# Nine row slots instead of thirteen, and k and v weights kept in SBUF from one token block to the next

## The edit

`rows` has 9 slots instead of 13. Part of the room, 16 KB of each partition, is a new buffer `kept_w` of two pieces. The k weights that part 0 loads stay in it and serve part 1 too; the v weights that part 0 loads stay in `spread_c` and serve part 1; later the v weights of layer 1 (part 2) are loaded into `kept_w` and serve part 3. So the loads of k and v for part 1 and of v for part 3 are gone, six pieces in all. With that, v and qi are projected one after the other instead of as one wide block, and in part 1 q and k as well. The early weights have five rotating slots (four of `wring`, one in `rows`) once the first nine pieces have been given out, up to the third `wq` block; a new piece takes the slot that was given out the longest ago. `spread_c` is cleared after part 1's v projection. The groups in which TensorE uses up v rows, and VectorE u rows, are as before.

```diff
--- before.py
+++ after.py
@@ -1,4 +1,6 @@
 from contextlib import ExitStack
+
+import collections
 
 import numpy as np
 
@@ -21,7 +23,7 @@
 RING = 4
 WSLOTS = 4
 FIRST_WSLOTS = 9
-SLOTS = 13
+SLOTS = 9
 HB, YB = 4, 6
 CONV_BANK, PV_BANK = 6, 4
 PARTS = 4
@@ -139,8 +141,17 @@
             job(*n)
 
     def project(p):
-        for name in ("cacg", "vqi", "ki", "qk"):
+        both("cacg", p)
+        if p == 2:
+            block("v", p)
+        job("v", p)
+        for name in ("qi", "ki"):
             both(name, p)
+        if p == 1:
+            both("q", p)
+            job("k", p)
+        else:
+            both("qk", p)
 
     for p in range(PARTS):
         l, t = divmod(p, 2)
@@ -246,10 +257,19 @@
     uses = [(n, h) for n in blocks for h in range(pieces(n))]
     use_at = {u: i for i, u in enumerate(uses)}
 
-    n_first = use_at[(("wq", 0, 0), 0)]
+
+
+    n_first = use_at[(("wq", 0, 2), 0)]
+    KEPT = {("k", 0): WSLOTS + 1, ("v", 0): WSLOTS + 3, ("v", 2): WSLOTS + 1}
     slot_of, use_before, held = [], [], {}
-    for i in range(len(uses)):
-        slot = i % FIRST_WSLOTS if i < n_first else (i - n_first) % WSLOTS
+    order = collections.deque(range(FIRST_WSLOTS))
+    for i, (name, h) in enumerate(uses):
+        if name in KEPT:
+            slot = KEPT[name] + h
+        else:
+            slot = next(s for s in order if s < (WSLOTS if i >= n_first else WSLOTS + 1 if i >= FIRST_WSLOTS else FIRST_WSLOTS))
+        order.remove(slot)
+        order.append(slot)
         slot_of.append(slot)
         use_before.append(held.get(slot))
         held[slot] = i
@@ -267,6 +287,7 @@
         xs = sb("xs", [P, 2, D])
         rows = sb("rows", [P, SLOTS, D])
         wring = sb("wring", [P, WSLOTS, 4 * 512])
+        kept_w = sb("kept_w", [P, 2, 4 * 512])
         g1 = sb("g1", [P, D])
         g2 = sb("g2", [P, D])
         ln_gb = sb("ln_gb", [P, 2, CW])
@@ -434,11 +455,13 @@
 
         def weight_slot(slot):
 
+
             if slot < WSLOTS:
                 return wring[:, slot, :]
+            if slot == WSLOTS:
+                return rows[:, 6:8, :].rearrange("p s n -> p (s n)")
             if slot < WSLOTS + 3:
-                at = 6 + 2 * (slot - WSLOTS)
-                return rows[:, at:at + 2, :].rearrange("p s n -> p (s n)")
+                return kept_w[:, slot - WSLOTS - 1, :]
             half = spread_c[:, 2 * (slot - WSLOTS - 3):2 * (slot - WSLOTS - 3) + 2, :, :]
             return half.rearrange("p g a c -> p (g a c)")
 
@@ -467,6 +490,8 @@
 
         def wait_slot_free(eng, n):
 
+            if 6 <= n < 8:
+                wait_weight_used(eng, max(i for i, s in enumerate(slot_of) if s == WSLOTS))
             if n >= SLOTS:
                 p, i = divmod(n - SLOTS, 2 * P)
                 if i < P:
@@ -541,7 +566,9 @@
                     small_loads(sp, 1)
                     ln_loads(sp, 1)
                     done_small = True
-                if use_before[i] is not None:
+                if name == ("v", 2):
+                    wait_full(sp, ("k", 1))
+                elif use_before[i] is not None:
                     wait_weight_used(sp, use_before[i])
                 if name[0] == "ki":
                     w = weight_slot(slot)[:, 0:KT * (DH + NI)].rearrange("p (k n) -> p k n", k=KT)
@@ -694,18 +721,21 @@
                         if between:
                             between.pop(0)()
 
-            def proj(name, lhs):
-
-                w = piece(name, 0)
+            def proj(name, lhs, kept=None):
+
+                w = piece(name, 0) if kept is None else kept_piece(kept, 0)
                 b, o = open_job(*name)
                 for h in range(2):
                     if h:
-                        w = piece(name, 1)
+                        w = piece(name, 1) if kept is None else kept_piece(kept, 1)
                     for j in range(4):
                         ins = pe.matmul(o, lhs[:, 4 * h + j, :], w[:, j, :], start=h + j == 0, stop=4 * h + j == 7)
-                    if h == 0:
+                    if h == 0 and kept is None:
                         ins.then_inc(piece_used, 1)
                 ins.then_inc(full[b], 1)
+
+            def kept_piece(name, h):
+                return weight_slot(slot_of[use_at[(name, h)]]).rearrange("p (k n) -> p k n", k=4)
 
             def proj_turned(block, name, rhs):
 
@@ -861,11 +891,19 @@
             def project(p):
 
                 proj_turned_wide(("cacg", p), hT, rhs_ready=(hT_ready, 2 * (p + 1)))
-                proj_wide(("vqi", p), hT)
+                proj(("v", p), hT, kept=None if p == 2 else ("v", p - 1))
+                proj(("qi", p), hT)
                 conv(p, 0)
                 key_index(p)
                 conv(p, 1)
-                proj_wide(("qk", p), hT, [lambda n=n: conv(p, n) for n in (2, 3, 4)])
+                if p == 1:
+                    proj(("q", p), hT)
+                    conv(p, 2)
+                    conv(p, 3)
+                    proj(("k", p), hT, kept=("k", 0))
+                    conv(p, 4)
+                else:
+                    proj_wide(("qk", p), hT, [lambda n=n: conv(p, n) for n in (2, 3, 4)])
                 conv(p, 5)
 
             def first(p):
@@ -1647,12 +1685,6 @@
                                  ALU.mult, ALU.add)
                     give(ins, name)
                     dve.sem_inc(h2T_ready, 1)
-                    for i in range(n_first - FIRST_WSLOTS, n_first):
-                        if slot_of[i] >= WSLOTS + 3:
-                            wait_weight_used(dve, i)
-                    seq_(dve.memset(spread_c[:, :, :, :].rearrange("p g a c -> p (g a c)"), 0.0))
-                if p == 0:
-                    wait_full(dve, ("h2T", 0, 1))
                     norm_h(1)
                 for blk in range(4):
                     choose(p, blk)
@@ -1665,6 +1697,8 @@
                         dots_to(0, FIRST_DOTS[blk])
                 if p == 0:
                     qk_norms(1)
+                    wait_full(dve, ("v", 1))
+                    seq_(dve.memset(spread_c[:, :, :, :].rearrange("p g a c -> p (g a c)"), 0.0))
                 finish_choice(p)
 
             def coefficients(p):
```

## The program it belongs to

```python
for l in range(DEPTH):                                   # 2 layers
    mod = (c_act @ w_ada[l] + b_ada[l])[:, None, :]
    sh1, sc1, g1, sh2, sc2, g2 = jnp.split(mod, 6, axis=-1)
    h = rms_norm(x) * (1.0 + sc1) + sh1
    proj = h @ w_in[l]
    q, k, v, qi, ki, wi, cu = jnp.split(proj, offs, axis=-1)   # q, k, v, qi: 512 columns each; cu: 1024
    ...                                                  # norms, rope, keys selected by an indexer
    attn = dsa_attention(q, k, v, qi, ki, wi).reshape(B, T, ATTN_WIDTH)
    conv = conformer_conv(cu, ...)
    mixed = jnp.concatenate([rms_norm(attn, ...), rms_norm(conv, ...)], axis=-1)
    x = x + g1 * (mixed @ w_out[l])
    h2 = rms_norm(x) * (1.0 + sc2) + sh2
    # peer_ffn, for each token and each of 8 heads:
    #   s1, s2 = top 16 of q1 @ keys1, of q2 @ keys2;  e, g = 16 best pairs and their softmax
    #   act = gelu(h2 . peer_u[e]);   y = sum over heads and pairs of g * act * peer_v[e]
    x = x + g2 * peer_ffn(h2, ...)
```

## The kernel as it stood

| | before |
|---|---|
| median of 3 | 1793.94 us |
| profiled execution | 1795.21 us, span 1793.4 us |
| busy: TensorE, VectorE, ScalarE, GpSimd | 57%, 60%, 15%, 57% of the span |
| moved by DMA | 696.14 MB, mean 388 GB/s |
| of it gathers (software queue) | 537.19 MB |
| of it weights and the rest (hardware queue) | 157.63 MB |
| mean granted clock of TensorE | 0.778 of full |

### Its profile

One profiled execution on the slowest core, in us unless ns is written; L12 is line 12 of the kernel. 1 busy time (PEld: TensorE's weight loads), 2 busy tenths in 40 slices (PEclk: granted clock), 3 DMA queues, 4 the chain that ended last, 5 costly groups with the idle time before them and its releaser, 6 DMA issues.

```text
span 1793.4 us, 20694 instructions
## 1 busy us (share of the span) xinstructions
PE 1016.4 (57%) x7409; PEld 606.8 (34%) x7409; DVE 1080.7 (60%) x2937; ACT 273.7 (15%) x753; POOL 1018.4 (57%) x1130
## 2 busy tenths in 40 slices
PE   5988886007896579640689548830578730004554
PEld 4667665003363256520236216620225400000111
DVE  1756899896248086848614836689721979992000
ACT  3221244002100024400110012610111000000000
POOL 2710536676554464536655675467665677776774
PEclk9989998557898679855789879975789965556888
DMA  9955999999999999999999999999999999999998
GB/s 351 379 187 197 410 405 357 410 410 409 391 409 408 404 409 396 388 409 409 409 358 408 409 409 405 409 394 410 409 384 409 382 410 410 409 410 409 409 409 329
DMA packets 199448, 696.14 MB, mean 388 GB/s; under 512 B 23974, under 2 KB 23990, under 8 KB 199346
## 3 DMA queue, kind: packets, MB, share of 16 engines
q0 software_dynamic: 147776, 537.19, 75.6%
q1 hardware_dynamic: 51570, 157.63, 22.9%
HBM read 693.70 MB, written 1.05 MB: 387 GB/s over the span
## 4 chain that ended last, share of the span: by engine, by line
DMA 44%; PE 23%; DVE 13%; POOL 12%; issue 6%; ACT 1%; SPq 0%; DVEq 0%; ACTq 0%; POOLq 0%
DMA rows<-in_peer_v,v_at 22%; DMA rows<-in_peer_u,u_at 19%; PE ps L805 8%; POOL rows L606 7%; POOL rows L614 6%; DVE rows L1331 5%; PE ps L760 4%; PE ps L732 3%; DMA wring<-in_w_in 2%; PE ps L705 2%; DMA spread_c<-in_w_ada 1%; PE ps L748 1%; PE ps L645 1%; PE ps L687 1%; ACT hT L1069 1%
## 5 line engine op out<-in xcount | busy, mean ns | idle before, releaser
L606 POOL DMA_INDIRECT rows<-in_peer_u,u_at x512 | 483.5, 944 | 407.0 <-DVE dots L1331 225.6
L1331 DVE CUSTOM_DVE_ANT_0 rows<-rows,ps 128x1024 f32<-128x1024 f32 x512 | 612.5, 1220 | 116.4 <-DMA rows<-in_peer_u,u_at 102.2
L614 POOL DMA_INDIRECT rows<-in_peer_v,v_at x512 | 488.7, 954 | 304.8 <-PE ps L805 180.0
L805 PE MATMUL ps<-rows,spread_c 128*32 128x512 f32 x2048 | 323.3, 759 | 210.6 <-DMA rows<-in_peer_v,v_at 210.5
L645 PE MATMUL ps<-ident,coef 128*128 128x128 f32 x4 | 1.9, 475 | 411.6 <-DVE coef L1674 411.6
L805 PEld LDWEIGHTS ps<-rows,spread_c 128*32 128x32 f32 x2048 | 70.7, 124 | 405.3 <-issue 403.1
L760 PEld LDWEIGHTS ps<-hT,wring 128*128 128x128 f32 x1248 | 149.4, 201 | 25.3 <-issue 23.3
L760 PE MATMUL ps<-hT,wring 128*128 128x128 f32 x1248 | 154.6, 286 | 1.2 <-ACTq L1073 1.2
L732 PE MATMUL ps<-wring,hT 128*128 128x512 f32 x288 | 138.1, 624 | 15.9 <-DMA wring<-in_w_in 10.1
L645 PEld LDWEIGHTS ps<-ident,coef 128*128 128x128 f32 x4 | 0.7, 182 | 413.5 <-DVE coef L1674 413.5
L1103 ACT ACTIVATE diag_eq<-ident,cwT 128x128 f32<-128x128 f32 x372 | 111.6, 387 | 35.4 <-PE ps L786 34.2
(11 more groups left out here) (220 smaller groups left out, 1144.6 us busy)
## 6 DMA issues: line engine op xcount, KB each, us to landing
wring<-in_w_in SPq DMA_DIRECT2D x43, 1024.0 KB, 15.8
wring<-in_w_ada SPq DMA_DIRECT2D x37, 1024.0 KB, 10.9
wring<-in_peer_wq SPq DMA_DIRECT2D x32, 1024.0 KB, 9.8
wring<-in_w_out SPq DMA_DIRECT2D x13, 1024.0 KB, 17.8
rows<-in_peer_u,u_at POOLq DMA_INDIRECT x512, 14.9
rows<-in_peer_v,v_at POOLq DMA_INDIRECT x512, 9.8
rows<-in_w_ada SPq DMA_DIRECT2D x6, 1024.0 KB, 16.3
spread_c<-in_w_ada SPq DMA_DIRECT2D x5, 1024.0 KB, 10.8
```

Source lines behind the costliest of these rows:

```text
L606: pool.indirect_dma_start(row(n), None, u_rows, bass.IndirectOffsetOnAxis(ap=u_at[:, p % 2, k:k + 1], axis=0)).then_inc(row_landed[n % SLO ...
L614: pool.indirect_dma_start(row(n), None, v_rows, bass.IndirectOffsetOnAxis(ap=v_at[:, p % 2, tok:tok + 1], axis=0)).then_inc(row_landed[n % ...
L805: ins = pe.matmul(ps[32 * g:32 * g + 32, YB + q, :], spread_c[:, g, a, :], row(n)[:, q * 512:q * 512 + 512], start=a == 0, stop=a == 31)
L1331: dve.tensor_tensor_reduce(out=row(n), in0=row(n), in1=h2_shown, scale=1.0, scalar=0.0, op0=ALU.mult, op1=ALU.add, accum_out=dots[:, k:k + ...
```

## Expected

DMA was taken to bound the kernel from about 180 us, at 409 GB/s plus its idle time. 1794 us less 14 us of gains plus 24 us of losses gave 1804 us, range 1784 to 1822 us.

## On the chip

The edit cost 7.0% of the run time.

The changed kernel takes 1917.62 us (median of 9 runs, 1913.57 to 1926.34) against 1792.36 us of the kernel before (median of 10 in the same comparison): the ratio is 1.0702, 95% interval 1.0681 to 1.0723. It is 125 us slower. 1804 us had been forecast, with 1784 to 1822 us as the range.

A forecast was written before the change was run, and what follows sets the result against it.

The forecast's parts named there:

- What bounds the kernel: From about 180 us to the end: DMA bounds, time being bytes over 409 GB/s plus the time in which DMA idles.
- The rival that the prediction named as the strongest: Whole kernel: stalls stay covered by weights under way and saved bytes count in full, 1783 us; chance of faster 0.26.
- The bytes saved: k and v weights of part 1, v of part 3: six pieces, 6.3 MB less, worth 15.4 us at 409 GB/s.
- The places: Gains by place: part 1's four pieces 5 of their 10 us, part 3's two 5 us, the start perhaps 4 us.
- TensorE's wait for the peer_wq weights: At the start: the oldest-first slot order shortens the 5.50 us wait by perhaps 4 us; five slots may take some back.
- The loss: Four fewer rows in flight, 2.1 MB or 5.1 us of cover at each stall of the consumers: 24 us lost.
- VectorE's stalls: Near 300 us, at the norms (740, 1170 us) and last scores (1400 us): 2 to 3 us each, about 9 us.
- The stalls that were priced: Output projections at 460 to 480, 900 to 920, 1320 to 1340 us: DMA idles about 5 us more each, 15 us.

## Review

### Why the forecast of 1804 us was wrong

**The main cause.** The nine slots turn the v rows from a stream that DMA bounds into a loop that waits for itself: TensorE gives a slot back, GpSimd issues the next gather into it, the row lands, and only then can TensorE go on. Holding the v rows under way down to nine, with everything else as before (13 slots, all weights loaded), took the kernel from 1792.4 to 1905.2 us: 112.8 of the 125.3 us. Holding the u rows down to nine alone cost 25.6 us, both together 141.5 us, and against that the six weight pieces that are loaded no more give back 13 to 17 us.

**What bounds the kernel: right, but only for as long as the rows are asked for in time.** The prediction said that from about 180 us on DMA bounds the kernel, at 409 GB/s, and took the time as bytes over 409 GB/s plus the idle time at stalls. That holds with 13 slots. In the last stage, the last 128 v rows of the kernel, in which no weights are loaded and no projection runs, the changed kernel moves 327 GB/s where the kernel before moves 398: DMA idles a little in every group of four. The rival that the prediction named as the strongest, that the saved bytes count in full (1783 us), went the other way from the result. That the kernel came out slower, as forecast, does not bear out the sum: the loss in it, 24 us, is a sixth of the 141.5 us that nine rows of both kinds cost.

**The bytes saved: right in size.** 6.3 MB less were forecast, and the profile shows 689.85 MB instead of 696.14. The gain was put at 14 us, and the kernel of before with at most nine rows of either kind under way lies 13 to 17 us above the changed one. The places are less sure. TensorE's wait for the peer_wq weights was to shrink by 4 us; it went from 5.50 to 3.11 us, and the work behind it began 1 us earlier. Against the kernel with nine rows of either kind, the stage with part 2's projections, which load as many weights as before, was 5.5 us shorter, which nothing here explains and which single traces cannot tell from chance.

**The loss: this step failed.** The prediction priced the four slots as cover at stalls alone, 5 us at each of three output projections and 9 us at VectorE's stalls, 24 us in all. It had no term for the round in which a slot is used again, and this loss came to 112.8 us for the v rows alone and 141.5 us for both kinds. That round could be read from the trace of the kernel before: TensorE takes v rows in groups of four, a group took 3.3 us with the clock at 1.2 GHz, and GpSimd issues one row every 1.24 us. With nine slots the last row of group g + 2 is the third gather that the release of group g lets through. In the changed kernel one round, read from its timeline, is 3.54 us from the start of a group to the first gather, 2.48 us to the third, and 6.25 us until group g + 2 starts on it: 12.27 us for eight rows, 1.53 us a row against DMA's 1.28 us; the mean of 22 rounds of the last stage is 12.8 us, 1.60 us a row. The last stage, 128 rows, took 201.1 us instead of 164.3 us. With 13 slots a round turns twelve rows, and the same 12.8 us would be 1.07 us a row (an estimate), under what DMA needs.

**The stalls that were priced: wrong place.** Each of three output projections was to idle DMA for 5 us more. In 20 us windows at the same work DMA moved 368, 282 and 377 GB/s there against 367, 300 and 351 before, 1 us more at the most. The lost cover shows somewhat later, at the score projections, where the kernel before moved 409 GB/s and the changed one 343, 308 and 333: 3.2, 4.9 and 3.7 us. The prediction looked for lost cover where DMA already idled; it also arises where thirteen rows had just been enough.

**The steps of this loop, one slot at a time.** Each slot more takes one issue of 1.24 us and some tenths out of the round. The changed kernel with ten slots was expected to take 174 us in the last stage, and took 176.4 us; the kernel before with at most eleven v rows under way was expected to leave DMA the bound, and took 165.4 us against 164.3 us. The whole kernel says the same: two v rows fewer under way cost 15.7 us, four cost 112.8 us. Cover lost at stalls, 1.28 us for each row and stall, would have been near to linear. Both parts are in it: with eleven, where the loop does not bind in the last stage, the three v stages that have other work in them lost 10.9 us together, so an estimate for four rows is twice that, 22 us, which leaves about 80 us to the loop, of the 103 us that nine cost in the four v stages of the trace. How the loop and the cover divide within these three stages was not measured apart.

**TensorE's clock is part of the loop.** As the rows come more slowly, TensorE idles more, and over the last stage its granted clock fell from 0.80 to 0.66; a group takes 3.2 us or more instead of 1.9 us more often (24 of its 32 groups, 15 before), so the slots come back later, and the rows more slowly still. With extra matmuls in the changed kernel, whose results nobody reads, the clock was 0.98 and the last stage took 184.8 us instead of 201.1 us (one run): about 16 of its 36.8 us are the clock's. The Trainium skill, page "TensorE: Matmul & The Clock Gate", section "Part 1: The HAM clock gate", says that the slow clock is the default and that activity lifts it; the trace agrees, 0.66 against 0.98 with TensorE busy 103 of 200 us and 175 of 184 us.

**The landing was the term that could not be taken from DMA's rate.** The 9.8 us from issue to landing before look like a queue that fewer rows would shorten. They did shorten, but only to 6.2 us. The step could still have been seen beforehand: 3.3 us for a group and 2.48 us to the third gather leave 4.4 us for the landing before eight rows take longer than DMA's 10.2 us (an estimate from the trace of the kernel before). The Trainium skill, page "DMA: Bandwidth & Descriptors", section "Anatomy of one DMA — SWDGE (gpsimd) path", fits a transfer issued from GpSimd with 2.0 us plus its bytes over 436 GB/s; for 0.52 MB that would be an estimate of 3.2 us. The gathers here did not come near: the median was 6.2 us in the changed kernel, and the measurement decides.

**VectorE's stalls: right in kind, too small.** They were priced at 9 us. With only the u rows held down to nine the kernel lost 25.6 us: 10.9 us before the first coefficients, and 7.9 and 8.1 us in two u stages. At one stall, of the q and k norms, DMA moved 287 GB/s instead of 363 over the same 20 us of work, 3.7 us of its time, where 2 to 3 us had been put. In the changed kernel part of this is hidden again by what the weights give back: its u stages are only 0.4 to 2.2 us longer, and the start up to the first coefficients is 8.0 us longer.

### What to carry to other kernels

For a ring of gathers, work out the round before the bandwidth: how many rows turn per round (the slots, rounded down to whole groups of the consumer), and what one round takes from the start of a group over the release, the issues that stand before the row needed, and the landing. As long as rows per round times DMA's time for a row is longer than the round, slots cost only cover at stalls; beyond that every slot costs in each group, and here the edge was sharp: two v rows fewer under way cost 1%, four cost 6%. The slots given up for the kept weights cost 141.5 us, and the six pieces saved gave 13 to 17 us. Whether fewer kept pieces with eleven or twelve slots would pay is not shown: two v rows fewer alone cost 15.7 us, as much as all six pieces gave.

### What the runs showed of the hardware

- A gather of 128 rows of 4 KB takes 6.2 us from issue to landing (median; 6.1 us in the last stage, where DMA moves 327 GB/s and is not full), and 9.8 us with 13 slots (9.3 us in the last stage, where it is full).
- GpSimd issues such a gather every 1.24 us (0.94 us and a gap of 0.30 us), and DMA takes 1.28 us for it: GpSimd is only 3% ahead, so by these numbers a pause of 1.7 us takes some 40 rows to be made good (an estimate).
- TensorE, working in bursts of one group, was given a mean clock of 0.80 with a group every 5.1 us, of 0.66 with one every 6.3 us, and of 0.98 with the gaps filled by other matmuls. So here a consumer that had been off the critical path was drawn into the loop by its own waiting.
